# Compression products of the attention keys and values: high and low parts side by side in one stationary tile, 512 weight columns moving, pieces among those of the kw and vw products

**Profile.** The page is one execution under the profiler, slowest core; times in us unless marked ns, Lnnn a source line. Parts: engine busy times, 40 slices in busy tenths (PEclk is TensorE's granted clock), DMA queues, the critical chain, the costliest instruction groups (busy, mean ns, idle before and its releaser), DMA issues.

```text
span 2715.5 us, 36135 instructions
## 1 busy us (share of the span) xinstructions
PE 2658.3 (98%) x15078; PEld 2313.4 (85%) x15078; DVE 1745.5 (64%) x2095; ACT 1230.0 (45%) x1675; POOL 12.5 (0%) x24
## 2 busy tenths in 40 slices
PE   8989999999999999999999999999999999999998
PEld 7889888888888888888888888888998799899987
DVE  7876797767575686665565444456656656756765
ACT  6446444433444434443433343345343444645554
POOL 0000000000000000000000000000000000000000
PEclk9989999999999999999999999999999999999999
DMA  9997826888686376466666555565555555754343
GB/s 351 352 339 255 296 70 239 310 287 293 202 279 140 109 250 246 155 232 234 234 217 230 189 196 188 186 202 186 186 176 170 173 174 187 229 174 141 109 155 124
DMA packets 317031, 574.68 MB, mean 212 GB/s; under 512 B 22447, under 2 KB 61687, under 8 KB 315592
## 3 DMA queue, kind: packets, MB, share of 16 engines
q1 hardware_dynamic: 314034, 561.50, 61.1%
q0 software_dynamic: 2368, 10.77, 1.2%
q10 hardware_dynamic: 470, 0.16, 0.0%
HBM read 568.17 MB, written 4.21 MB: 211 GB/s over the span
## 4 chain that ended last, share of the span: by engine, by line
PE 90%; DVE 5%; ACT 2%; DMA 2%; issue 1%; SPq 0%; ACTq 0%; DVEq 0%
PE tile_ps L996 82%; PE misc_ps L996 5%; DVE w_lo L2058 2%; ACT w_hi L1546 1%; DMA w_raw<-in_w_mem_kv 1%; DMA w_raw<-in_w_in 1%; PE misc_ps L1335 1%; PE misc_ps L1178 1%; DVE probs_t L2160 1%; PE misc_ps L1423 0%; DVE strip_wide L2160 0%; ACT mem_t L1775 0%; PE misc_ps L1075 0%; DVE stats L2386 0%; DVE o_lo L2371 0%
## 5 line engine op out<-in xcount | busy, mean ns | idle before, releaser
L2058 DVE TENSOR_TENSOR w_lo<-w_raw,w_hi 128x1024 fp32r<-128x1024 f32 x866 | 1018.0, 1217 | 798.5 <-ACT w_hi L1546 796.3
L1546 ACT ACTIVATE w_hi<-w_raw 128x1024 fp32r<-128x1024 f32 x866 | 866.0, 1048 | 1165.6 <-PE tile_ps L996 1113.3
L996 PE MATMUL tile_ps<-w_hi,h_hi 128*128 128x512 f32 x1504 | 468.1, 392 | 2.4 <-DVE w_lo L2058 1.5
L996 PE MATMUL tile_ps<-w_lo,h_hi 128*128 128x512 f32 x1504 | 464.3, 389 | 0.0
L996 PE MATMUL tile_ps<-w_hi,h_lo 128*128 128x512 f32 x1504 | 463.8, 389 | 0.0
L996 PEld LDWEIGHTS tile_ps<-w_lo,h_hi 128*128 128x128 f32 x1504 | 282.3, 188 | 59.2
L996 PEld LDWEIGHTS tile_ps<-w_hi,h_lo 128*128 128x128 f32 x1504 | 282.3, 188 | 59.1
L996 PEld LDWEIGHTS tile_ps<-w_hi,h_hi 128*128 128x128 f32 x1504 | 279.0, 188 | 59.8 <-issue 3.3
L996 PE MATMUL tile_ps<-h_hi,w_hi 128*128 128x256 f32 x1648 | 275.9, 286 | 13.4 <-DVE w_lo L2058 10.7
L996 PE MATMUL tile_ps<-h_lo,w_hi 128*128 128x256 f32 x1648 | 272.7, 284 | 0.0
L996 PE MATMUL tile_ps<-h_hi,w_lo 128*128 128x256 f32 x1648 | 272.6, 284 | 0.0
(11 more groups left out here) (395 smaller groups left out, 2440.7 us busy)
## 6 DMA issues: line engine op xcount, KB each, us to landing
w_raw<-in_w_in SPq DMA_DIRECT2D x89, 1024.0 KB, 5.0
w_raw<-in_ffn_w_in SPq DMA_DIRECT2D x88, 1024.0 KB, 4.8
w_raw<-in_ada_w SPq DMA_DIRECT2D x80, 1024.0 KB, 5.0
w_raw<-in_w_out SPq DMA_DIRECT2D x48, 1024.0 KB, 5.1
w_raw<-in_ffn_w_down SPq DMA_DIRECT2D x44, 1024.0 KB, 5.1
w_raw<-in_b_w_in SPq DMA_DIRECT2D x33, 1024.0 KB, 5.2
w_raw<-in_a_w_in SPq DMA_DIRECT2D x32, 1024.0 KB, 5.4
w_raw<-in_w_kv SPq DMA_DIRECT2D x24, 1024.0 KB, 5.0
```

The lines of the kernel that those rows point to most:

```text
L996: return nc.tensor.matmul(o, l, r, start=start, stop=stop, skip_group_check=True)
L1546: f(w_hi[s_ % 2][:, hf], w_raw[r % 4][:, hf], ACT.Copy).then_inc(cut_hi, 1)
L2058: ins = v.tensor_tensor(w_lo[s_ % 2][:, hf], w_raw[r % 4][:, hf], f32(w_hi[s_ % 2][:, hf]), ALU.subtract)
```

**Starting point.**

| what | value |
|---|---|
| median of 3 runs | 2716.66 us (2716.28 to 2716.75) |
| span of the profiled execution, its own time as the trace has it | 2715.5 us |
| PE busy | 2658.3 us, 98% of the span, 15078 matmuls |
| weight loads (PEld) | 2313.4 us, 85% |
| DVE busy | 1745.5 us, 64% |
| ACT busy | 1230.0 us, 45% |
| mean granted TensorE clock | 0.995 of full speed |

**Task.**

```python
hn = rmsnorm_2(h, kv_norm_g)
kv = (hn @ w_kv).reshape(b, s, 6, NSA_KV_HEADS, HEAD_DIM)
k_c, v_c, k_s, v_s, k_w, v_w = [kv[:, :, i] for i in range(6)]
n_cmp = (s - CMP_LEN) // CMP_STRIDE + 1
def compress(z, pe, w1, w2):                       # w1 is 4096 x 256, w2 is 256 x 128
    zb = z[:, blk] + pe[None, None, :, None, :]
    zb = zb.transpose(0, 1, 3, 2, 4).reshape(b, n_cmp, NSA_KV_HEADS, CMP_LEN * HEAD_DIM)
    return jax.nn.silu(zb @ w1) @ w2
k_cmp = compress(k_c, cmp_pe[0], cmp_w1[0], cmp_w2[0])
v_cmp = compress(v_c, cmp_pe[1], cmp_w1[1], cmp_w2[1])
```

**Patch.** The high and low parts of z go into one tile `z_both` of 128 columns for each of the 32 chunks: z_hi in columns 0 to 59, zeros in 60 to 63 (POOL sets them once), z_lo in 64 to 123. The two weight buffers become one tensor `w_cut`, so that one matmul can move the 256 high and the 256 low columns of a chunk together. One matmul with 124 stationary and 512 moving columns then replaces three with 60 and 256; the low x low product, which was left out before, is computed with them. The four quarters are summed later: DVE adds the two column halves when it reads the tile out (`hidden_sum`, a copy and an addition of 124 x 256), and four plain matmuls with `two_ident` (two identities on top of each other) transpose and add the two row halves; Silu moves behind that.

The pieces of `cmp_k1` go among those of `nsa_kw`, and those of `cmp_v1` among those of `nsa_vw`, in the order 0 1 0 1 0 1 1 0 (0 is the kw or vw product, 1 the compression). Both tiles of a pair are open in PSUM at once. `nsa_high(3)` and `residual_low(3)` move from `cmp_k1` to the first piece of `nsa_q`.

```diff
+class Pair:
+    def __init__(self, name, parts, turn):
+        self.name, self.parts, self.turn = name, parts, turn
+        self.split, self.rider, self.turns, self.dmas = True, 0, 1, 1
+        self.tiles = self.body = len(parts)
+        self.kp = self.slots = sum(p.kp for p in parts) // len(parts)
+        n, self.pieces = [0] * len(parts), []
+        for k in turn:
+            self.pieces.append((parts[k], n[k]))
+            n[k] += 1
+            if n[k] == parts[k].kp:
+                parts[k].done_at = [len(self.pieces)]
+        assert n == [p.kp for p in parts]
...
-             Product("nsa_kw", 1, 4), Product("nsa_vw", 1, 4, mode="N"),
-             Product("cmp_k1", 1, 4, kc=8, width=CMP_HID, mode="R"),
-             Product("cmp_v1", 1, 4, kc=8, width=CMP_HID, mode="R"),
+             Pair("kw_and_k1", (Product("nsa_kw", 1, 4), Product("cmp_k1", 1, 4, kc=8, width=CMP_HID, mode="R")),
+                  (0, 1, 0, 1, 0, 1, 1, 0)),
+             Pair("vw_and_v1", (Product("nsa_vw", 1, 4, mode="N"), Product("cmp_v1", 1, 4, kc=8, width=CMP_HID, mode="R")),
+                  (0, 1, 0, 1, 0, 1, 1, 0)),
              Product("nsa_q", 3, 4), Product("nsa_gl", 1, 1, kc=16, width=P),
...
+        _q.p0, _q.p1, _q.t0, _q.t1 = _g.p0, _p, _g.t0 + _k, _g.t0 + _k + 1
+        G[_q.name] = _q
...
-        w_hi = [at(f"w_hi{i}", WHI + 8 * KB * i, [P, 2048], F32R) for i in range(2)]
-        w_lo = [at(f"w_lo{i}", WLO + 8 * KB * i, [P, 2048], F32R) for i in range(2)]
+        w_cut = at("w_cut", WHI, [P, 2, 2, 2048], F32R)
+        w_hi, w_lo = ([w_cut[:, part, i, :] for i in range(2)] for part in range(2))
...
-        z_hi = [at(f"z_hi{i}", BIG + (24, 40)[i] * KB, [P, CMP_LEN, NSA_G * NCMP], F32R) for i in range(2)]
-        z_lo = [at("z_lo0", BIG + 32 * KB, [P, CMP_LEN, NSA_G * NCMP], F32R),
-                at("z_lo1", OB + 16 * KB, [P, CMP_LEN, NSA_G * NCMP], F32R)]
+        z_both = [at("z_both0", BIG + 24 * KB, [P, CMP_LEN, P], F32R), at("z_both1", OB + 16 * KB, [P, CMP_LEN, P], F32R)]
+        z_hi, z_lo = ([t[:, :, 64 * k:64 * k + NSA_G * NCMP] for t in z_both] for k in range(2))
         hidden = at("hidden", OB + 8 * KB, [P, 4, NSA_G * NCMP])
-        hid_rows = at("hid_rows", OB + 24 * KB, [NSA_G * NCMP, 2, CMP_HID])
+        hid_rows = at("hid_rows", BIG + 40 * KB, [P, 2, CMP_HID])
+        two_ident = at("two_ident", BIG + 42 * KB, [P, NSA_G * NCMP])
...
+            def load_pair(name):
+                g = G[name]
+                for e, (part, q) in enumerate(g.pieces):
+                    r = g.at[e]
+                    free_slot(g, 0, r)
+                    sp.dma_start(w_raw[r % 4][:, 0:part.kc * part.width].rearrange("p (c n) -> p c n", c=part.kc),
+                                 SRC[part.name](0, 0, part, q)).then_inc(landed[r % 4], 16)
...
+            pool.wait_ge(piece_done, G["pool_out"].p1)
+            for n_ in range(2):
+                pool.memset(z_both[n_][:, :, NSA_G * NCMP:64].bitcast(F32), 0.0).then_inc(zp_pad, 1)
...
+            def side_by_side(name, operands, ready=(), between=()):
+                g, between = G[name], iter(between)
+                for e_, (part, q) in enumerate(g.pieces):
+                    ps, tk = psum_tile(part, 0)
+                    if q == 0:
+                        pe.wait_ge(tk, part.t0 // 2)
+                        for s_, v_ in ready if part.mode == "R" else ():
+                            pe.wait_ge(s_, v_)
+                    s_ = g.s0 + e_
+                    pe.wait_ge(cut_lo, s_ + 1)
+                    hi, lo = (t[s_ % 2][:, 0:part.kc * part.width].rearrange("p (c n) -> p c n", c=part.kc) for t in (w_hi, w_lo))
+                    for c in range(part.kc):
+                        k = q * part.kc + c
+                        begin, end = k == 0, k == part.kp * part.kc - 1
+                        if part.mode == "R":
+                            last = mm(ps[0:64 + NSA_G * NCMP, 0:2 * CMP_HID], operands[1][:, k, 0:64 + NSA_G * NCMP],
+                                      w_cut[:, :, s_ % 2, c * CMP_HID:(c + 1) * CMP_HID], begin, end)
+                            continue
+                        x_hi, x_lo = (t[:, k, :] for t in operands[0])
+                        for a, (w, x_) in enumerate(((hi, x_hi), (lo, x_hi), (hi, x_lo))):
+                            first, final = begin and a == 0, end and a == 2
+                            if part.mode == "T":
+                                for b in range(BLK):
+                                    last = mm(ps[:, b * S:(b + 1) * S], w[:, c, b * P:(b + 1) * P], x_, first and b % 2 == 0, final)
+                            else:
+                                for tt in range(TT):
+                                    last = mm(ps[:, tt * NT:(tt + 1) * NT], x_[:, tt * P:(tt + 1) * P], w[:, c, :], first, final)
+                    last.then_inc(piece_done, 1)
+                    do_next(between)
...
-            for name in ("vc", "ks", "vs", "kw"):
+            for name in ("vc", "ks", "vs"):
                 product(f"nsa_{name}", *h)
+            side_by_side("kw_and_k1", ((h_hi, h_lo), z_both[0]), ready=[(zp_ready, 1), (zp_pad, 2)])
             turn_x_scaled = [lambda tb=tb: turn_residual("nsa", tb) for tb in range(BLK)]
-            product("nsa_vw", *h, between=turn_x_scaled)
-            for n_, kv in enumerate("kv"):
-                product(f"cmp_{kv}1", of(z_hi[n_]), of(z_lo[n_]), ready=[(zp_ready, n_ + 1)])
+            side_by_side("vw_and_v1", ((h_hi, h_lo), z_both[1]), ready=[(zp_ready, 2)],
+                 between=[turn_x_scaled[0], None, turn_x_scaled[1], None, turn_x_scaled[2], None, None, turn_x_scaled[3]])
...
-                        last = nc.tensor.transpose(bank[0][:, (2 * n_ + j) * n60:(2 * n_ + j + 1) * n60],
-                                                   hid_rows[:, n_, j * P:(j + 1) * P], ident[0:n60, 0:n60])
+                        at_ = 2 * n_ + j
+                        last = mm(bank[0][:, at_ * n60:(at_ + 1) * n60], hid_rows[0:64 + n60, n_, j * P:(j + 1) * P],
+                                  two_ident[0:64 + n60, :], at_ == 0, True)
...
+            def side_by_side(name, takes, between=(), hold=False):
+                g, between = G[name], iter(between)
+                assert g.precut == 1
+                for e in range(1, len(g.pieces) + 1):
+                    cut(g, 0, g.s0 + e, g.p0 + e, g.at[e])
+                    let_go()
+                    do_next(between)
+                    for part, take in zip(g.parts, takes):
+                        if part.done_at[0] == e and take:
+                            held.append((0, lambda part=part, take=take: take_tile(part, take, 0, 0)))
+                if not hold:
+                    let_go()
...
-            product("nsa_kw", between=placed({2: lambda: scale_x(0), 3: lambda: scale_x(1)}))
-            product("nsa_vw", scaled_rows(vw), between=placed({tb + 1: lambda tb=tb: nsa_high(tb) for tb in range(3)}))
+            side_by_side("kw_and_k1", (None, None), between=placed({4: lambda: scale_x(0), 6: lambda: scale_x(1)}))
+            side_by_side("vw_and_v1", (scaled_rows(vw), None), hold=True,
+                 between=placed({2: lambda: nsa_high(0), 4: lambda: nsa_high(1), 6: lambda: nsa_high(2)}))
             n60 = NSA_G * NCMP
-            for n_, kv in enumerate("kv"):
-                product(f"cmp_{kv}1", copy_to(lambda i, tb, g: hid_rows[:, n_, :], ACT.Silu),
-                        between=() if n_ else [lambda: nsa_high(3)])
             def copy_hidden():
                 act.wait_ge(hid_turned, 1)
-                f(hidden[:], bank[0][:, 0:4 * n60].rearrange("p (a b) -> p a b", a=4), ACT.Copy).then_inc(hid_ready, 1)
-            product("nsa_q", copy_to(chunks(nsa_q)), between=placed({4: copy_hidden}))
+                f(hidden[:], bank[0][:, 0:4 * n60].rearrange("p (a b) -> p a b", a=4), ACT.Silu).then_inc(hid_ready, 1)
+            product("nsa_q", copy_to(chunks(nsa_q)), between=placed({0: lambda: nsa_high(3), 4: copy_hidden}))
...
-            product("nsa_kw", by_root(four(kw), 2), between=[lambda: z_low(1)])
-            product("nsa_vw", between=placed({tb + 1: lambda tb=tb: residual_low("nsa", tb) for tb in range(3)}))
-            product("cmp_k1", between=[lambda: residual_low("nsa", 3)])
-            product("cmp_v1")
-            product("nsa_q", between=placed({**{2 * i_ + j: lambda name=name, t=t, j=j: turn_key_heads(name, t, j)
+            def hidden_sum(n_):
+                def take(i, tb, g, ps, tk):
+                    tile_is_done(dve, g, i, tb)
+                    rows_ = slice(0, 64 + NSA_G * NCMP)
+                    own.wait(v.tensor_copy(hid_rows[rows_, n_, :], ps[rows_, 0:CMP_HID]))
+                    v.tensor_tensor(hid_rows[rows_, n_, :], hid_rows[rows_, n_, :], ps[rows_, CMP_HID:2 * CMP_HID], ALU.add).then_inc(tk, 1)
+                return take
+            def stacked_identity():
```

(44 more changed lines are left out.)

**Outcome.** The kernel needs nearly the same time, 0.4% more.

The change takes 2726.18 us (median of 5, 2725.01 to 2730.39) against 2716.66 (2713.91 to 2718.65): 9.5 us or 0.40% slower, ratio 1.004, 95% interval 1.003 to 1.0051. The forecast was 2727.5, slower with a chance of 0.80; the measured time lies in the range of 2720.5 to 2731.5. In the profiles the span grew from 2715.5 to 2724.4 us, 8.9 us.

A forecast was written before the change was run, and what follows sets the result against it. The loop of weight cuts was taken to bound the compression pieces, with PE waiting. Loop and tile waits +5.2 us and slow clock +5.7 made +10.9 on 2716.66, forecast 2727.5 us, range 2720.5 to 2731.5.

The forecast's parts named there:

- the stretch: First matmul of nsa_kw to first of nsa_q: 76.2 us before, 81.4 forecast at full clock, 85 to 90 expected in the profile.
- The loop: Cutting of weight pieces by ACT and DVE: 3.75 us from a piece's end to the start of the piece after next.
- Double pieces: Two short compression pieces in a row between long ones: 6.1 us among kw's pieces, 6.4 among vw's.
- The tiles: Start of vw and of q: PE waits 5.0 and 3.6 us for the PSUM tile of the product just finished.
- The clock: Slow matmuls after PE pauses: +2.5 us at vw, +1.55 at q, +1.6 among kw's pieces; together +5.7.
- pair 1: kw's pieces woven with those of cmp_k1: 36.7 us at full clock, with one of three 1.74 us pauses counted slow.
- rival 1: Whole stretch at full clock: same loop and tile waits, no slow matmuls, +5.2 us, 2721.9; chance 0.17.
- The turning of the hidden rows: Four plain matmuls for `hidden` replacing transposes: costed at nothing, at most 0.7 us.
- the tile waits don't hold PE: First matmul of vw and of q: read-outs land while the cuts run, 2.6 us less than before, 2714.1; chance 0.07.
- PE alone setting the time: Whole stretch: cuts run ahead and only PE's matmuls count, 12.9 us less, 2703.8; chance 0.03.
- all three pauses of pair 1 bring the low clock: Pauses among kw's pieces: all three slow instead of one, +3.2 us, 2730.7; chance 0.18.
- rival 5: Compression pieces: a 512-column matmul takes 0.46 us instead of 0.231, +4.8 us, 2732.3; chance 0.03.

The follow-up runs named there:

- second run: The change, but kw and vw are read out before the cut of the next piece instead of behind it: 2718.62 us against 2716.33 before, ratio 1.0007.
- first: The change, but vw and cmp_v1 exchange their PSUM tiles: 2714.87 us against 2716.33 before, ratio 0.9996.
- fifth: The change, plus 19 matmuls of 512 columns on PE in the wait before vw: 2723.5 us against 2715.8 before, ratio 1.003.
- sixth run: The change with exchanged tiles, and PE beginning a piece in the pairs once its first half is cut: 2707.35 us against 2715.8 before, ratio 0.997.
- third run: The change with every 512-column matmul of cmp_k1 done twice: 2725.96 us against 2716.33 before, ratio 1.0038.

**Why the prediction was right.**

It held in sign, size and mechanism, and the terms can be laid beside the trace. At full clock the stretch was forecast with 81.4 us; the trace has 84.3 - 1.65 - 1.6 = 81.05. The part that was guessed is the clock, and there luck had a share.

- **The loop.** 3.75 us forecast; measured 3.77 (the long piece ends where the short one begins, at 2283.95, and the next long one begins at 2287.72). Twice the matmuls left the two single pieces at 3.77, and cuts by halves shortened each pause by 1.14 us. The loop is shown.
- **Double pieces.** 6.1 and 6.4 forecast. 6.0 with exchanged tiles; in pair 2 of the change the long piece at 2353.46 starts 6.5 us after the one ahead ended (2347.15, less 0.16).
- **The tiles.** 5.0 forecast, 4.9 measured (4.74 idle and 0.16); 3.6 forecast, 3.5 measured (the turn starts at 2359.04, q at 2362.51). Exchanging the tiles removed both and the slow matmuls behind them: 11.0 us. The clause "the read-out itself isn't the trouble, the cut ahead of it is" is what the second run shows: 1.3 us with the read-out first.
- **The clock.** Its sign was right, one size was off. For the first piece of vw I took +2.5 us from the row after a pause of 4.45 us. It was 7.35 - 0.16 - 5.54 = 1.65, since the clock came back after some 3.5 us and not after 5. With that size the stretch took 84.3 us, just under the 85 to 90 that I had named as a sign. For q 1.55 forecast; the four pieces there took 24.69 against 23.27, 1.4. In pair 1 one of the three pauses was followed by the low clock, 9.42 - 7.8 = 1.6 us. I had counted one because 1.74 lies between 1.46 and 1.86; that was a guess, and it came out.
- **The row at 1.86 us.** I took from one profile that a pause of 1.86 us is followed by the low clock, and wrote in rival 1 that each pause of 1.86 us or more was. The kept traces have the same pause, 1.85 or 1.86 us, near 2082 us in all nine kernels. The low clock follows in five (the kernel before and the first, second, fifth and sixth run) and not in four. In the change it doesn't:

```profile
2083.51 1.20 PE L1035 MATMUL tile_ps<-w_cut,o_hi 128*128 128x512 f32 x4 [1.86 <-DVE o_lo L2300]
...
2089.08 1.89 PE L1035 MATMUL misc_ps<-mem_k,mem_q 128*128 128x256 f32 x8
```

  From the restart to the matmuls on `mem_k` it is 5.57 us here and 7.14 before. The change does nothing at this place, and both outcomes occur in the old order as well as in woven kernels, so its profile is 1.6 us better off there by chance, as far as nine profiles tell. I had named a move of more than 1 us outside of the stretch as a sign of being wrong; this is one, and the change isn't its cause.
- **The turning of the hidden rows.** I put 0 with a bound of 0.7. It took 0.84 us in place of 0.39, +0.45. It is within the bound. The row that I took it from, matmuls on `hidden`, counts each plain float32 matmul twice (x4 for two); the four of the change are x8 in the trace, two of 60 columns for each:

```profile
L1035 PE MATMUL misc_ps<-two_ident,hid_rows x8: 218/275/275, 2387.0 to 2387.8; 124*128 124x60 f32 x8
```

The sum by the trace: from kw to q 84.3 - 76.2 = 8.1, q's slow matmuls 1.4, the hidden rows 0.45, less 1.0 for a stretch that began 1.0 earlier (2278.20 against 2279.16): 9.0, the difference of the spans (8.9) but for rounding. The 1.0 is the pause near 2082 us: the change reached it 0.6 us later and left it 1.0 earlier. Without that chance the spans would differ by 10.5 us; the forecast for the same terms was 9.3, 1.55 and 0, 10.9 in all. The term that was too large is the 2.5, and the one that was missing is the 0.45.

The rivals: full clock throughout (2721.9) is out by the windows. That the tile waits don't hold PE is out by the 4.74 us; the Trainium skill's case in "HAM oscillation — how this bites in real kernels" (TensorE: Matmul & The Clock Gate), where a second PSUM buffer brought nothing, doesn't carry over: here the tile was worth 11.0 us. PE alone setting the time is out by the doubled matmuls. That all three pauses of pair 1 bring the low clock, as one could read the Trainium skill's "A second HAM failure mode: psum-queue depth-cycling" (the same page), was two thirds wrong: one of three here. The matmul with two runs of moving columns has the price of any with 512 (rival 5): eight from 2283.95 end at 2285.94, 1.99 with the modelled tail, and sixteen take 3.82 in the third run, 0.23 for each further one.

**What to carry to other kernels.**

Here the weights are prepared piece by piece through two buffers, and the time from the end of one piece to the start of the piece after next is set by the two engines that cut, 3.75 us. Every piece shorter than that pays it. Cutting matmuls out of a short piece between long ones then gives nothing: such a piece cost 3.77 us, where a piece of the old run cost 3.49 (27.89 / 8). What helps is a shorter loop (cuts by halves), and only then did the weaving pay. Before weaving two products, write down which PSUM tile each one begins in and what stands ahead of that tile's read-out in its engine's queue. And price a pause of PE with the slow matmuls behind it: of the 10 us that the trace shows lost from kw on, about half were clock (1.65 at vw, 1.4 at q, 1.6 in pair 1: 4.65). And look at one place in several profiles before taking the price of a pause from it.
